# A hybrid retention and S5 encoder on eight cores: the setup in another order and layout

### What does this kernel compute?

```python
def _trunk(x, ...):
    h = _rms_norm(x, norm_mix[i])
    proj = h @ w_in[i]                                   # 1024 -> 2560
    q, k, v, g, u = jnp.split(proj, [512, 1024, 1536, 2048], axis=-1)
    ret = _retention(q, k, v, g, ret_gn_gain[i])         # rotary q and k, decay, 4 heads
    ssm = _s5(u, lam, log_dt, B, C, d_skip, glu_w, glu_b)  # complex diagonal scan, two directions
    x = x + jnp.concatenate([ret, ssm], axis=-1) @ w_out[i]
    x = x + _conv_ffn(_rms_norm(x, norm_ffn[i]), ...)    # D_FF 2816
    return _rms_norm(x, norm_final)

def _rotary(x, pos):                                     # cos and sin of pos * inv_freq
    ang = pos[:, None] * inv_freq[None, :]
    cos, sin = jnp.cos(ang), jnp.sin(ang)
    return jnp.concatenate([x1 * cos - x2 * sin, x1 * sin + x2 * cos], axis=-1)

def _s5(...):                                            # per direction d
    dt = jnp.exp(log_dt[d]); mag = jnp.exp(lr * dt)
    ar, ai = mag * jnp.cos(li * dt), mag * jnp.sin(li * dt)
    bbr, bbi = ...                                       # B scaled by (a - 1) / lambda
    # x_t = a x_(t-1) + bb u_t ;  y += Re(C x)
```

### Which lines change?

The summary and far tables change places: FC, far stores and taps come first, then FB and its transposes. The rotary angles are computed by GpSimd after its first conversions, and ScalarE writes the sines straight to COS and SINS. The conversions of heads 1 to 3 move behind the angles. The buffers are laid out anew, so that the first four tiles of x, their squares, their norms and the first two normalised tiles come during the setup, and the loads of wu and of head 0 wait for the summary stores. VectorE loses the eight operations on the angles and the two of `dve_rope_last`; its loop over FC, the copies to EC on GpSimd, the tap matmuls on TensorE and the copies of far tables and taps on ScalarE now stand ahead of what belongs to FB; GpSimd's summary stores follow its far stores. The core of the diff, without these moves and without the layout of the buffers:

```diff
@@ sp_program, sp_norm, load_head
-            sync.wait_ge(*c_dve["last"])
+            sync.wait_ge(*c_dve["C", 3, 1])
             sync.wait_ge(*p_tap[31])
+            sync.wait_ge(*a_far[3, 1])
             sync.wait_ge(*a_tap[31])
-            for i in range(2):
-                sync.wait_ge(*st_sum[i][2 + i])
-                sync.wait_ge(*st_far[i][2 + i])
             sp_norm_ahead(sync, 0)
...
                         sync.wait_ge(*cv_u[0])
+                        sync.wait_ge(*st_sum[1][3])
                     sync.dma_start(out=wu, in_=wI_unit(UNIT_U, 512)).then_inc(*l_wu(s))
...
                 sync.wait_ge(*cv_h[h][2])
+                if h == 0:
+                    sync.wait_ge(*st_sum[0][2])
@@ pool_program
-            for h in range(4):
...
+            convert_head(gpsimd, 0)
+
+            gpsimd.wait_ge(*c_act["invf"])
+            gpsimd.tensor_scalar(out=ta, in0=lidx, scalar1=invf[:, 0:1], scalar2=1.0 / TWO_PI, op0=ALU.mult, op1=ALU.mult).then_inc(*c_pool("ta"))
+            gpsimd.wait_ge(*c_pool["ta"])
+            gpsimd.tensor_single_scalar(out=tb_, in_=ta, scalar=0.25, op=ALU.add).then_inc(*c_pool("tb"))
+            for name, t in (("sin", ta), ("cos", tb_)):
+                gpsimd.wait_ge(*c_pool["tb"])
+                gpsimd.tensor_single_scalar(out=t2_ if name == "sin" else lidx, in_=t, scalar=MAGIC, op=ALU.add).then_inc(*c_pool(name, 0))
+                gpsimd.wait_ge(*c_pool[name, 0])
+                gpsimd.tensor_single_scalar(out=t2_ if name == "sin" else lidx, in_=t2_ if name == "sin" else lidx, scalar=MAGIC, op=ALU.subtract).then_inc(*c_pool(name, 1))
+                gpsimd.wait_ge(*c_pool[name, 1])
+                gpsimd.tensor_tensor(out=t, in0=t, in1=t2_ if name == "sin" else lidx, op=ALU.subtract).then_inc(*c_pool(name + "_arg"))
 
             gpsimd.wait_ge(*c_dve["pw"])
+            gpsimd.wait_ge(*c_pool["cos_arg"])
...
+            for h in range(1, 4):
+                convert_head(gpsimd, h)
             gpsimd.dma_start(out=wO, in_=w_out_d).then_inc(*cv_o(0))
             gpsimd.dma_start(out=wG, in_=glu_w_d).then_inc(*cv_g(0))
...
+            for q in range(4):
+                if q == 3:
+                    for i in range(AHEAD):
+                        rstd(gpsimd, a_ss[0, i], g_rs(0, i), 0, i)
+                gpsimd.wait_ge(*a_sT[q, 3])
+                gpsimd.dma_start(out=s5sum[:, q * 4096:(q + 1) * 4096], in_=stgB[q % 2]).then_inc(*st_sum[q % 2](q))
@@ act_setup
-            for k in ("sin", "cos"):
-                scalar.wait_ge(*c_dve[k + "_arg"])
-                scalar.activation(out=ta if k == "sin" else tb_, in_=ta if k == "sin" else tb_, func=AF.Sin, scale=SIN_SCALE).then_inc(*c_act(k))
+            scalar.wait_ge(*c_pool["sin_arg"])
+            scalar.wait_ge(*c_dve["sgn"])
+            scalar.activation(out=SINS, in_=ta, func=AF.Sin, scale=sgn[:, 0:1]).then_inc(*c_act("sin"))
+            scalar.wait_ge(*c_pool["cos_arg"])
+            scalar.activation(out=COS, in_=tb_, func=AF.Sin, scale=SIN_SCALE).then_inc(*c_act("cos"))
...
+                if q == 3:
+                    for i in range(AHEAD):
+                        act_sq(scalar, 0, i)
@@ dve_program
-            dve_rope_tables(vector)
+            dve_identities(vector)
...
+            for i in range(AHEAD_HB):
+                dve_hb(vector, 0, i)
@@ pe_setup, pe_norm
...
-                tensor.wait_ge(*a_sT[3, 3])
+                tensor.wait_ge(*a_sT[3, 1])
...
+                        if s == 0:
+                            tensor.wait_ge(*a_sT[3, 3])
                         tensor.wait_ge(*l_wv[s])
```

More of the change, by code:

```diff
@@ L198, in emit @@
             cvals[16 + h] = 128.0 * LN_G[h] + LNSC
-        M.top = MBASE
-        taps = M.alloc(32 * 496 * 2, BF16, "p (g m) -> p g m", g=32)
+        taps = at(0, 32 * 496 * 2, BF16, "p (g m) -> p g m", g=32)
+        stgC = [at(32 + 8 * i, 8192, BF16, "p (r m) -> p r m", r=2) for i in range(2)]
+        FB = [at(48 + 8 * i, 8192, BF16, "p (r m) -> p r m", r=2) for i in range(2)]
+        prod = [at(64 + 8 * i, 8192, F32) for i in range(2)]
+        EB = [at(80 + 2 * i, 2048, F32, "p (g t) -> p g t", g=32) for i in range(2)]
+        Braw_r, Braw_i = [at(84 + 2 * i, 2048, F32, "p (g c) -> p g c", g=32) for i in range(2)]
+        M.top = MBASE + 88 * 1024
+        BBr = M.alloc(2048, F32, "p (g c) -> p g c", g=32)
+        BBi = M.alloc(2048, F32, "p (g c) -> p g c", g=32)
+        BDr = [M.alloc(2048, F32, "p (g c) -> p g c", g=32) for _ in range(2)]
+        BDi = [M.alloc(2048, F32, "p (g c) -> p g c", g=32) for _ in range(2)]
+        Cr_ = M.alloc(2048, F32, "p (g c) -> p g c", g=32)
+        Ci_ = M.alloc(2048, F32, "p (g c) -> p g c", g=32)
+        Cn_ = M.alloc(2048, F32, "p (g c) -> p g c", g=32)
+        diagD = M.alloc(2048, F32, "p (g c) -> p g c", g=32)
         identf = M.alloc(512, F32)
@@ L208, in emit @@
         sgn = M.alloc(64, F32)
-        nd = M.alloc(384 * 4, F32)
-        nidx = M.alloc(1024, F32)
+        drep = M.alloc(128, F32)
         sm = {}
@@ L217, in emit @@
         PWi = M.alloc(17 * 128, F32, "p (q g) -> p q g", q=17)
-        MPi = M.alloc(9 * 128, F32, "p (q g) -> p q g", q=9)
[L219 to L238, removed]
+        assert M.top <= MBASE + 120 * 1024
+        stgB = [at(kb, 8192) for kb in (120.5, 170.5)]
+        EC = [at(128.5 + 2 * i, 2048, F32, "p (g t) -> p g t", g=32) for i in range(2)]
+        FC = [at(132.5 + 16 * i, 16384, F32, "p (r m) -> p r m", r=2) for i in range(2)]
+        M.top = MBASE + 165 * 1024
+        MPi = M.alloc(9 * 128, F32, "p (q g) -> p q g", q=9)
+        nd = M.alloc(384 * 4, F32)
+        nidx = M.alloc(1024, F32)
+        lidx, ta = stgB[0].bitcast(F32), stgB[1].bitcast(F32)
+        tb_, t2_ = (at(48 + 8 * i, 8192, F32) for i in range(2))
         mixT = at(0, 32768, BF16, "p (k t) -> p k t", k=8)
@@ L555, in pool_program @@
             gpsimd.dma_start(out=wI_unit(UNIT_U, 512), in_=w_in_cols(3072, 512)).then_inc(*cv_u(0))
-            for h in range(4):
-                gpsimd.dma_start(out=wI_unit(unit_g(h), 128), in_=w_in_cols(2048 + h * 128, 128)).then_inc(*cv_h[h](0))
-                gpsimd.dma_start(out=wI_unit(unit_q(1, h), 256), in_=w_in_cols(1024 + h * 256, 256)).then_inc(*cv_h[h](1))
-                gpsimd.dma_start(out=wI_unit(unit_q(0, h), 256), in_=w_in_cols(h * 256, 256)).then_inc(*cv_h[h](2))
+            convert_head(gpsimd, 0)
[10 more added lines that the diff above has]
+                gpsimd.tensor_tensor(out=t, in0=t, in1=t2_ if name == "sin" else lidx, op=ALU.subtract).then_inc(*c_pool(name + "_arg"))
             gpsimd.wait_ge(*c_dve["pw"])
+            gpsimd.wait_ge(*c_pool["cos_arg"])
+            for ri, PW in enumerate((PWr, PWi)):
+                gpsimd.tensor_copy(out=EC[ri][H0, :, :], in_=PW[H0, 1:17, :].rearrange("p q g -> p g q")).then_inc(*c_et("C", ri, 0))
+                gpsimd.tensor_copy(out=EC[ri][H1, :, :], in_=PW[H1, 16:0:-1, :].rearrange("p q g -> p g q")).then_inc(*c_et("C", ri, 1))
             for ri, PW in enumerate((PWr, PWi)):
@@ L576, in pool_program @@
                 gpsimd.dma_start(out=far_v[:, :, q, :], in_=stgC[q % 2]).then_inc(*st_far[q % 2](q))
+            for q in range(4):
[4 more added lines that the diff above has]
+                gpsimd.dma_start(out=s5sum[:, q * 4096:(q + 1) * 4096], in_=stgB[q % 2]).then_inc(*st_sum[q % 2](q))
             for s in range(NSEQ):
-                for i in range(AHEAD if s > 0 else 0, 16):
+                for i in range(AHEAD, 16):
                     rstd(gpsimd, a_ss[s, i], g_rs(s, i), 0, i)
@@ L584, in pool_program, with convert_head @@
                 pool_ffn(gpsimd, s)
+        def convert_head(gpsimd, h):
+            gpsimd.dma_start(out=wI_unit(unit_g(h), 128), in_=w_in_cols(2048 + h * 128, 128)).then_inc(*cv_h[h](0))
+            gpsimd.dma_start(out=wI_unit(unit_q(1, h), 256), in_=w_in_cols(1024 + h * 256, 256)).then_inc(*cv_h[h](1))
+            gpsimd.dma_start(out=wI_unit(unit_q(0, h), 256), in_=w_in_cols(h * 256, 256)).then_inc(*cv_h[h](2))
         def rstd(gpsimd, squares, done, a, i):
@@ L735, in act_setup @@
                     scalar.activation(out=taps[0:16, g, :], in_=pbf(4 + g % 4)[0:16, 0:496], func=AF.Copy).then_inc(*a_tap(g))
+            for q in range(4):
+                if q == 3:
+                    for i in range(AHEAD):
+                        act_sq(scalar, 0, i)
+                for b in range(4):
+                    scalar.wait_ge(*p_sT[q, b])
+                    if q >= 2 and b == 0:
+                        scalar.wait_ge(*st_sum[q % 2][q - 2])
+                    scalar.activation(out=stgB[q % 2][:, b * 1024:(b + 1) * 1024], in_=pbb(b), func=AF.Copy).then_inc(*a_sT(q, b))
         def act_sq(scalar, s, i):
@@ L745, in act_norm @@
         def act_norm(scalar, s):
+            if s == 0:
+                for i in range(2):
+                    scalar.wait_ge(*st_far[i][2 + i])
             for i in range(18):
```

(45 more changed lines are left out.)

### What does the profiler show before the change?

One profiled execution on the slowest core, in us unless ns is written; L12 is line 12 of the kernel. 1 busy time (PEld: TensorE's weight loads), 2 busy tenths in 40 slices (PEclk: granted clock), 3 DMA queues, 4 the chain that ended last, 5 costly groups with the idle time before them and its releaser, 6 DMA issues.

```text
span 2960.3 us, 45867 instructions; the slowest of 8 cores (2924.9 to 2960.3 us)
## 1 busy us (share of the span) xinstructions
PE 2586.3 (87%) x14664; PEld 1379.6 (47%) x14664; DVE 1900.5 (64%) x2800; ACT 1258.6 (43%) x2027; POOL 997.1 (34%) x1214
## 2 busy tenths in 40 slices
PE   0184987899999999988789999999988789999998
PEld 0142543444545544544454545545544454545544
DVE  7953577645747745596946856745596946847744
ACT  1243232544635524423455635524423455625533
POOL 3002187322313312147622323312147622313322
PEclk9796998987999999999999999999999999999999
DMA  9348588857223244500247323234400248333242
GB/s 107 80 101 188 100 101 102 180 171 241 86 98 103 86 142 150 167 22 26 82 162 259 139 86 114 86 142 150 168 22 26 105 155 270 115 96 103 84 157 79
DMA packets 117208, 359.11 MB, mean 121 GB/s; under 512 B 12704, under 2 KB 51232, under 8 KB 100768
## 3 DMA queue, kind: packets, MB, share of 16 engines
q1 hardware_dynamic: 77472, 320.53, 33.3%
q0 software_dynamic: 39504, 35.65, 9.6%
HBM read 321.55 MB, written 89.13 MB: 139 GB/s over the span
## 4 chain that ended last, share of the span: by engine, by line
PE 70%; DVE 11%; issue 6%; DMA 4%; POOL 4%; SPq 2%; ACT 2%; DVEq 0%; POOLq 0%; ACTq 0%
PE ph L1624 28%; PE ph L1609 15%; PE ph L1451 6%; PE ph L1584 6%; PE ph L1403 3%; DVE big L1050 2%; PE ph L1372 2%; DMA big<-wU_s 2%; PE ph L1567 1%; DMA big<-x 1%; SPq L511 1%; PE ph L1344 1%; PE ph L1421 1%; DVE big L1229 1%; PE ph L1345 1%
## 5 line engine op out<-in xcount | busy, mean ns | idle before, releaser
L1624 PE MATMUL ph<-big 128*128 128x412 bf16 (+2 forms) x5280 | 946.9, 343 | 22.3 <-DVE big L1302 11.8
L1624 PEld LDWEIGHTS ph<-big 128*128 128x128 bf16 x5280 | 521.6, 99 | 446.6 <-issue 38.6
L905 ACT ACTIVATE big<-ph,big 128x410 f32<-128x410 f32 (+1 forms) x660 | 455.1, 693 | 342.9 <-PE ph L1624 334.0
L1297 DVE SCALAR_TENSOR_TENSOR big<-ph,big 128x410 f32<-128x410 f32 (+2 forms) x660 | 420.7, 640 | 202.4 <-ACT big L905 202.1
L680 POOL TENSOR_TENSOR big<-big 128x410 bf16<-128x410 f32 (+2 forms) x330 | 323.1, 980 | 595.5 <-ACT big L887 595.5
L1451 PE MATMUL ph<-big 128*128 128x512 bf16 x1920 | 457.2, 388 | 0.3 <-DVE big L1174 0.3
L1609 PE MATMUL ph<-big 128*128 128x512 bf16 x2112 | 457.3, 379 | 0.0
L1302 DVE SCALAR_TENSOR_TENSOR big<-ph,big 128x410 f32<-128x410 f32 (+1 forms) x660 | 391.5, 635 | 0.0
L1609 PEld LDWEIGHTS ph<-big 128*128 128x128 bf16 x2112 | 206.6, 98 | 248.5
L1451 PEld LDWEIGHTS ph<-big 128*128 128x128 bf16 x1920 | 190.5, 100 | 205.0 <-issue 16.5
L589 POOL TENSOR_SCALAR big<-big 128x1 f32<-128x1 f32 x144 | 42.6, 296 | 704.5 <-ACT big L894 421.3
(11 more groups left out here) (183 smaller groups left out, 3106.4 us busy)
## 6 DMA issues: line engine op xcount, KB each, us to landing
big<-wU_s SPq DMA_DIRECT2D x99, 1024.0 KB, 5.6
big<-x SPq DMA_DIRECT2D x96, 512.0 KB, 5.2
x_s<-big SPq DMA_DIRECT2D x48, 512.0 KB, 3.4
big<-x_s SPq DMA_DIRECT2D x48, 512.0 KB, 5.1
y<-big SPq DMA_DIRECT2D x48, 512.0 KB, 3.4
big<-wD_s SPq DMA_DIRECT2D x3, 5632.0 KB, 28.3
big<-wI_s SPq DMA_DIRECT2D x24, 512.0 KB, 3.8
big<-s5sum_s SPq DMA_DIRECT2D x6, 2048.0 KB, 13.9
```

The costliest lines, as they stand in the source:

```text
L905: scalar.activation(out=acc[slot_of(gi, k)][vg][:, 0:b - a], in_=pbf((k % 2) * 2 + vg)[:, off:off + b - a], func=AF.Identity, scale=cw[:, ...
L1297: vector.scalar_tensor_tensor(out=A_[:, lo:n], in0=pbf((k % 2) * 2 + vg)[:, off + lo - 1:off + n - 1], scalar=cw[:, vg * NCT + c, 0:1], in ...
L1624: inst = tensor.matmul(pbf((k % 2) * 2 + vg)[:, 0:z1 - z0], lhsT=wup[n % NWU][:, kt, vg, (c % 2) * 128:(c % 2 + 1) * 128], rhs=h2T[:, kt, ...
```

### What were the times without the change?

| what | value |
|---|---|
| time, median of 3 runs | 2939.52 us (2937.64 to 3269.9) |
| profiled execution: time / span of its slowest core | 2961.79 us / 2960.3 us |
| spans of the eight cores in it | 2924.9 to 2960.3 us |
| TensorE busy over the span | 2586.3 us (87%) |
| VectorE busy over the span | 1900.5 us (64%) |
| GpSimd busy over the span | 997.1 us (34%) |
| TensorE, VectorE, GpSimd busy in the first 220 us | 79.2, 164.7, 34.5 us |

### What did the forecast say?

In the setup VectorE sets the pace, then TensorE. A 48 us gain, less 10 to 20 us of GpSimd delay and about 5 us at the x tiles, leaves about 30 us: 2910 us, between 2891 and 2928 us.

### What happened to the run time?

The edit saved 0.71% of the run time.

The changed kernel takes 2928.18 us, the median of 8 runs (lowest 2920.97), against 2940.27 us for the kernel before in the same rounds; the ratio is 0.9929, with a 95% interval of 0.9903 to 0.9955. Executions in which one die ran at a lower clock are left out of the ratio and of every median from here on, and so the changed kernel takes 2924.97 us, some 15 us less than the kernel before; the ratio stands for 21 us (13 to 29). The forecast was 30 us.

A forecast was written before the change was run, and what follows sets the result against it.

The forecast's parts named there:

- a new order lets the tap matmuls, x and w_v run under VectorE's products: Setup: with far tables first, some 65 us of TensorE taps and the x and w_v loads overlap VectorE's second product set.
- The first V matmul was put at 182 us: End of setup: if nothing else moved, VectorE's products end at 175 us and V matmuls start near 182 us.
- 48 us of gain: Setup: gain from the earlier V matmuls if nothing else moved, before the two deductions.
- 13.8 us for the angles: Start of setup: VectorE loses the rotary angles, 8.73 to 22.5 us, saving 13.8 us.
- GpSimd's instructions delay VectorE: Setup: GpSimd computing angles slows VectorE's short dependent operations; 10 to 20 us of delay taken.
- the discount: Setup: the delay from GpSimd's angle instructions was taken as 10 to 20 us out of up to 33 us.
- the whole upper bound: Setup: eight GpSimd instructions of 2048 elements, at four times a copy at most, delay VectorE up to 33 us.
- 5 us would go at the x tiles: First sequence's normalisation: the old wait for w_v let x tiles run ahead; about 5 us of that is lost.
- the tap stores stay: x queue: the 24 us of tap stores stay where they were.
- The way to the other side: Setup: GpSimd holds VectorE 33 us, far-table stores queue behind weight conversions, taps end last; no gain, about 2945 us.

### Why was the prediction right in direction and too high in gain?

The changed kernel came out 0.5% faster by the medians and 0.7% by the ratio, where 1% was forecast; its 2924.97 us lie 3 us inside the upper end of the stated range of 2891 to 2928 us. **The main cause of the missing gain: GpSimd's eight operations on the rotary angles last 38.9 us and hold VectorE's short dependent operations for about 30 us of them, so VectorE's big products, which the whole setup waits for, start at 90.67 us instead of 73.88 us.** With the angles back on VectorE and the rest of the change kept, the kernel took 2908.11 us, a ratio of 0.9889 (0.9873 to 0.9904); with the angles alone moved to GpSimd in the kernel before, 2954.64 us, a ratio of 1.005 (1.0032 to 1.0068). So the change is a gain of about 1.1% from its other parts, less about 0.5% that the move of the angles costs.

Point by point:

- That a new order lets the tap matmuls, x and w_v run under VectorE's products, and that VectorE then sets the end: right. The first V matmul was put at 182 us if nothing held VectorE. With seven of the eight angle operations left out it starts at 184.1 us; in the changed kernel it starts at 212.9 us, which is 182 us and the 30 us of the hold. Before it was 230.9 us. The time agrees: 48 us of gain were put down if nothing else moved, of them 13.8 us for the angles; with the seven operations left out the kernel took 2895.51 us, 46 us less than before, and with the angles on VectorE, so that only the order and the layout count, 33 us less, where the terms leave 34 us.
- That GpSimd's instructions delay VectorE: right, and read from eight operations that took 6.27 us beside GpSimd's copies. The size was the step that failed. The prediction took it that VectorE gets about one operation in per GpSimd instruction, worked out up to 33 us for eight instructions of 2048 elements, at four times a copy of 512 at most, and then took 10 to 20 us of that, without a row for the discount. The eight took 38.9 us, seven of them more than four copies' 4.15 us, and in that time VectorE finished 29 operations, not eight; but these need only about 8 us. Nearly the whole upper bound came in: 30 us. The delay minus the 13.8 us of work taken off VectorE is the 16.8 us by which its products start later.
- That 5 us would go at the x tiles, and that the tap stores stay: the stores stayed, at 24.8 us, and the loss was smaller. From the first V to the first S5 input matmul the stage took 70.3 us before and 72.0 us after, so 1.7 us went. Moving the load of w_u with its wait out of the way of the x tiles brought nothing that can be told from the noise (2922.89 us; the S5 input matmuls 0.3 us earlier).
- The sum as measured: the first V matmul is 18 us earlier, the first S5 input matmul 16.3 us, and the median time about 15 us lower. By the prediction's own terms, 48 us minus 30 us minus 2 us gives 16 us. With 30 us in place of its 10 to 20 us, and its 5 us for the x tiles, the forecast would have been some 2927 us: the range held the result because it was drawn wide, not because its middle was right.
- The way to the other side: its first half, GpSimd holding VectorE for the full 33 us, nearly happened. Its second half, taps that end last behind delayed far stores, did not: the tap matmuls ran on to 171 us while VectorE worked until 207 us.

The Trainium skill's page GPSIMD Engine Reference, section Key points, says that GpSimd shares its SBUF interfaces with VectorE and contends with VectorE instructions that have two SBUF inputs or run in a two-port mode. The trace agrees for two-input operations: beside the angles those of 32 elements took 0.95 to 1.3 us on average, where the kernel before has 0.19 to 0.23 us. One-input operations with a constant were held too, 1.8 us on average against 0.18 us; that these short ones run in a two-port mode no run shows. The same page of the Trainium skill, section Elementwise — side-by-side cycle accounting, gives 4497 ns for an f32 addition of two tensors of 2048 elements on GpSimd. The trace has 4.54 us for the subtraction. The section Engine selection of that page of the Trainium skill calls one-input operations roughly line-rate on GpSimd. Here six of the eight have one input; the one with two multiplications took 1.97 us, but the other five took 5.4 us each, longer than the two-input ones, and the measurement decides. All of them ran beside VectorE's operations, so what they take alone no run shows.

### What carries over to other kernels?

Work moved to an idle engine is free only if it takes nothing that the busy engine needs at that moment: here a chain of short dependent VectorE operations was held under long GpSimd instructions, and 13.8 us of work taken off VectorE cost it 30 us. When a trace shows such a hold once, multiply it by the new instructions' full length and discount it only for work that a row shows getting through: here 38.9 us less 8 us. And a busy engine may be a held one: compare the mean of one operation with the same shape elsewhere before reading busy time as work.

### What did the runs show that was not expected?

A one-input GpSimd operation on 128x2048 f32 with a single add or subtract takes 5.36 to 5.45 us, in the changed kernel and also in the kernel before with the angles moved; the one with two multiplications took 1.97 to 2.01 us, and the two-input subtraction 4.54 to 4.59 us. Why the simpler form is the slower one was not tried, nor what each takes while VectorE is idle.

The hold seems to go both ways; no run tests it. The GpSimd operation that raises one column to a power, in the changed kernel, first beside VectorE's big products, then without them (timeline of GpSimd):

```profile
200.07 2.59 POOL L615 TENSOR_TENSOR big<-big 128x1 f32<-128x1 f32 x1
...
210.63 0.56 POOL L615 TENSOR_TENSOR big<-big 128x1 f32<-128x1 f32 x1
```

It takes 2.59 us beside products of 2.3 us each, and 0.56 us while VectorE is idle.
